# ScalarE copies the turned weights ahead of the convolution's work in a time slot

**Trace summary.** How to read it: one execution, slowest core, us unless ns; L and a number is a source line. 1 busy time by engine, 2 the same in 40 slices (tenths; PEclk the granted TensorE clock), 3 DMA queues, 4 the chain that set the end, 5 groups by cost and what they waited for, 6 DMA issues and landing times.

```text
span 2054.3 us, 31573 instructions; the slowest of 8 cores (2046.4 to 2054.3 us)
## 1 busy us (share of the span) xinstructions
PE 1943.4 (95%) x12520; PEld 1019.9 (50%) x12520; DVE 736.1 (36%) x1416; ACT 363.5 (18%) x815; POOL 178.5 (9%) x198
## 2 busy tenths in 40 slices
PE   2499999999999999999799999999999999999998
PEld 1465556554555555434455454545444454545443
DVE  3425668752122221212511505143341515142327
ACT  2316445441111111001410000000000000000023
POOL 3002122010001000000000000000000000000000
PEclk9999999999999999999799999999999999999999
DMA  9719255263555655596335535346274445355324
GB/s 214 142 28 154 29 67 71 32 78 50 62 62 64 76 76 81 134 187 82 62 42 82 83 41 83 50 74 83 44 100 59 68 59 82 42 83 67 58 62 164
DMA packets 210311, 163.19 MB, mean 79 GB/s; under 512 B 15540, under 2 KB 194422, under 8 KB 206264
## 3 DMA queue, kind: packets, MB, share of 16 engines
q0 software_dynamic: 200448, 123.74, 44.8%
q1 hardware_dynamic: 9720, 37.43, 5.6%
HBM read 274.79 MB, written 14.03 MB: 141 GB/s over the span
## 4 chain that ended last, share of the span: by engine, by line
PE 92%; DVE 3%; DMA 3%; issue 2%; ACT 1%; SPq 0%; DVEq 0%; ACTq 0%; POOLq 0%
PE psum L483 77%; PE psum L570 10%; DMA arena<-w_o 2%; DVE arena L1058 1%; PE psum L516 1%; PE psum L654 1%; DMA arena<-hsel 1%; DVE arena L1277 1%; PE psum L494 1%; PE psum L626 1%; PE psum L643 1%; ACT arena L921 0%; PE psum L783 0%; DVE arena L1062 0%; DVE arena L1190 0%
## 5 line engine op out<-in xcount | busy, mean ns | idle before, releaser
L483 PE MATMUL psum<-arena 128*128 128x512 bf16 (+3 forms) x9744 | 1610.9, 328 | 7.7 <-DMA arena<-w_o 4.9
L483 PEld LDWEIGHTS psum<-arena 128*128 128x128 bf16 x9744 | 824.2, 98 | 793.0 <-issue 18.3
L1306 DVE TENSOR_TENSOR arena<-arena,psum 128x512 bf16<-128x512 f32 x132 | 73.1, 554 | 613.3 <-PE psum L483 613.3
L1312 DVE TENSOR_TENSOR arena<-arena,psum 128x512 f32<-128x512 f32 x360 | 246.3, 687 | 74.9 <-PE psum L483 74.1
L570 PE MATMUL psum<-arena 128*128 128x512 bf16 x1024 | 240.8, 383 | 0.0
L997 ACT ACTIVATE arena<-psum 128x512 f32<-128x512 f32 x132 | 64.9, 491 | 896.0 <-PE psum L483 896.0
L570 PEld LDWEIGHTS psum<-arena 128*128 128x128 bf16 x1024 | 97.0, 99 | 99.6 <-issue 4.3
L1251 DVE TENSOR_TENSOR arena<-arena,psum 128x512 f32<-128x512 f32 (+1 forms) x48 | 26.6, 554 | 251.9 <-PE psum L483 251.9
L966 ACT ACTIVATE arena<-psum 128x512 f32<-128x512 f32 (+1 forms) x96 | 47.1, 491 | 322.0 <-PE psum L483 321.4
L391 POOL DMA_DIRECT2D arena<-w_g x22 | 25.2, 1146 | 690.5 <-PE psum L483 690.5
L391 POOL DMA_DIRECT2D arena<-w_in x38 | 39.5, 1047 | 519.7 <-PE psum L483 360.2
(11 more groups left out here) (134 smaller groups left out, 745.3 us busy)
## 6 DMA issues: line engine op xcount, KB each, us to landing
arena<-w_in POOLq DMA_DIRECT2D x22, 1024.0 KB, 17.2
arena<-w_g POOLq DMA_DIRECT2D x22, 1024.0 KB, 10.1
arena<-w_u POOLq DMA_DIRECT2D x22, 1024.0 KB, 14.3
arena<-w_d POOLq DMA_DIRECT2D x22, 1024.0 KB, 8.1
arena<-x_ext SPq DMA_DIRECT2D x19, 1024.0 KB, 10.5
arena<-w_in POOLq DMA_DIRECT2D x16, 768.0 KB, 10.7
arena<-w_o POOLq DMA_DIRECT2D x8, 1024.0 KB, 30.7
y<-arena SPq DMA_DIRECT2D x8, 1024.0 KB, 3.9
```

What stands on the lines that cost most here:

```text
L483: ins = e.matmul(out, lhsT=l, rhs=r, start=(k == 0), stop=(k == last))
L1306: e.tensor_tensor(out=guT[j % 2][:, mi, r0:r0 + n], in0=sgl[it % NSG][:, 0:n], in1=bank(gate_bank[it] + 1)[:, 0:n], op=ALU.mult).then_inc( ...
L1312: e.tensor_tensor(out=hs, in0=hs, in1=bank(down_bank[g]), op=ALU.add).then_inc(v_dn, 1)
```

**Starting point.**

- time, median of 3: 2057.47 us (2055.82 to 2433.6)
- the profiled execution: 2055.8 us
- its span on the slowest core (1): 2054.3 us
- TensorE busy: 1943.4 us (95%)
- VectorE busy: 736.1 us
- ScalarE busy: 363.5 us

**Reference program.**

```
xn = rms_norm(x, g_mix)
b_gate, c_gate, h_conv, q, k, v, gate_c, gate_a = split(xn @ w_in)
u = c_gate * h_conv
conv_out = w[0]*u[t-2] + w[1]*u[t-1] + w[2]*u[t]
y_conv = (b_gate * conv_out) @ w_conv_out
p = softmax(q k^T / 8 + rel_bias, with a sink, over a window of 128)   # 16 query heads, 4 kv heads
y_attn = (p @ v) @ w_attn_out
h = x + (sigmoid(gate_c)*y_conv + sigmoid(gate_a)*y_attn) @ w_o
y = rms_norm(h + (silu(hn @ w_gate) * (hn @ w_up)) @ w_down, g_final),   hn = rms_norm(h, g_ffn)
```

**Change tried.** In ScalarE's program the call of `turned` moves from behind the convolution's step of the slot to ahead of it. The same instructions run, with the same waits. The functions called are unchanged.

```diff
                     elif t % 5 == 0 and t >= 5:
                         queries(t // 5, 2)
+                if t % 2 == 0 and s % 2 == 1 and 0 <= (s - 3) // 2 < NP // 2:
+                    turned((s - 3) // 2)
                 if t >= NQS:
                     conv((t - NQS) // 13, (t - NQS) % 13)
                 if t % 2 == 0:
-                    if s % 2 == 1 and 0 <= (s - 3) // 2 < NP // 2:
-                        turned((s - 3) // 2)
                     if s < NP:
                         weights(s)
```

**Effect.** Faster: a run takes 0.83% less time than it did.

The changed kernel takes 2039.43 us, the median of 5 runs, against 2056.76 us: ratio 0.9917, 95% interval [0.9903, 0.9931]. That is 17.3 us faster by the medians, about 0.8%. In some executions of either kernel the cores of one die ran longer at a lower granted clock (2433.6 us before, 2129.22 us after), and every ratio here leaves such runs out.

A forecast was written before the change was run, and what follows sets the result against it. TensorE was taken to set the pace: 13.6 us of waits plus about 4 us of slow groups, at most 17.6 us, less 2 us for hidden VectorE waits, gives 15.6 us, 2057.5 to about 2042 us, range 2036 to 2056.

The forecast's parts named there:

- The tap holds the copy, and the copy holds TensorE, in four slots: Output matmuls wait for ScalarE's copy behind a tap needing a same-slot u, in four slots; 13.6 us in 9 waits.
- Four waits of 3.3 us make 13.2 us: TensorE's waits for the copy in steps 5 and 11 of a chunk: 13.2 us, nearly all of the 13.6.
- The forecast's sum: On TensorE's path: 13.6 us of waits plus about 4 us of slow groups, less 2 us, making 15.6 us.
- Slow groups, about 4 us over three or four stalls: TensorE's half groups after stalls run slow, granted clock 0.97; 1.1 to 1.4 us each, about 4 us in all.
- The 2.87 us: Time of TensorE's half group after the stall shown in the timeline, set against a usual 1.73 us.
- Take off 2 us for waits on VectorE that the stalls hid: Waits on VectorE hidden by TensorE's stalls would appear after the change; 2 us taken off the gain.
- The delay to the factor copies costs nothing: The change adds about 1 us of delay to the factor copies, which have slack.
- The forecast way to 2067 us: Factor copies and exponentials start 1.0 us later in some ten slots; nearly full VectorE delivers weights late, TensorE waits: 2067 us.
- The main term: TensorE's output matmuls waiting for ScalarE's copy of the turned weights, held behind the tap: 13.6 us in 9 waits.

**Why the prediction was right, and where its terms were off.**

Main cause, shown: ScalarE does its program strictly in order. In four time slots of the mixed stage (steps 5 and 11 of a convolution chunk, where these fall on a slot with a copy) the convolution's tap, ScalarE's first product with the gated input u, waited for a u that VectorE forms late in the same slot. The copy of the turned (transposed) attention weights, whose data was ready some 3 to 4 us before, stood behind it (in the longest of the four the transposes ran from 375.02 to 375.41 us and the copy began at 379.27 us). TensorE, whose output matmuls (weights times values) read the copy, waited 2.79, 2.77, 3.28 and 2.79 us for it. With the copy ahead of the tap these waits are gone (13.6 to 1.9 us in all), and by the starts of the output matmuls that gave 12.3 us. Moving the copy in those four slots alone gave 2039.94 us, as the whole change; moving it in the other twenty of the 24 slots alone gave 2055.74 us, as the kernel before (2056.32 us). The Trainium skill (PSUM — Partial Sum Buffer, section Engine vs sequencer instructions) also says that ScalarE's queue is first in, first out. The trace agrees, with the copy starting at 379.27 us, behind a tap that sat idle 3.55 us, and at 0.46 us after its releaser once it stands first.

Second cause, shown: behind three of the four stalls, on the slowest core, TensorE ran for a while at 1.2 GHz in place of 2.4 GHz (a granted clock of 0.86 over 12 us each). With the stalls filled with 96 matmuls whose results are overwritten, and the copy no earlier, the clock stayed at 1.00 and the kernel took 2051.56 us against 2056.32 us. That is 4.8 us (2.7 to 6.6 us by the interval), of which the traces give 4.4 us to the clock; the traces before and after the change give it 4.5 us. The Trainium skill (TensorE: Matmul & The Clock Gate, section What's actually happening) says that a gate halves the array's clock when the array has been idle and gives it back when it is busy. The trace agrees behind three stalls, with half-group matmuls of up to 634 ns before and none over 379 ns after the change; behind the second stall, of 2.77 us, the clock did not fall.

The steps of the prediction:

- "The tap holds the copy, and the copy holds TensorE, in four slots": right, down to the number of slots.
- "Four waits of 3.3 us make 13.2 us": over by 1.6 us. The longest wait was taken for all four; the other three are 2.8 us, and the four make 11.6 us. The forecast's sum then took in all nine waits, 13.6 us, where 11.7 us went. The other 1.9 us of the 13.6 us have other causes and stayed: in three slots the sample's exponential (L931) stands ahead of the copy on ScalarE, and in two slots of the queries' part TensorE's group between turning and output is a short one of 128 columns, 1.06 us, about as long as the copy itself.
- "Slow groups, about 4 us over three or four stalls": three stalls, 4.5 us by the traces and 4.4 to 4.8 us by the run with the stalls filled. The 2.87 us is a length in the timeline, where a half group at full clock has 1.89 us; 1.73 us is its share of the chain, and the two were mixed, so that group was slow by 1.0 us and not 1.1 us. The output matmuls just ahead of the slow half groups were slow too (0.87 to 1.01 us in place of 0.61 us), and they were left out.
- "Take off 2 us for waits on VectorE that the stalls hid": this step failed. No such wait appeared. In the changed kernel TensorE is busy 60.00 of 60 us in two of the four windows from 240 to 480 us, and VectorE, 51.10 us in its fullest, keeps up.
- "The delay to the factor copies costs nothing": right; with the copy first only in the twenty other slots, where all of the factor copies and none of the late taps are, the ratio to the kernel before was 0.9998 [0.9988, 1.0008]. The forecast way to 2067 us, later factor copies and exponentials that make a nearly full VectorE late, had no part that came true. The exponentials stand behind both the copy and the convolution's work in either kernel, so the change could not put them later by 1 us, and VectorE was busy 30 to 50 of 60 us in these windows, which is not nearly full.

The mechanism was right; that the number came within 3 us is in part luck, as the errors offset one another. The sum was 13.6 + 4 - 2 = 15.6 us. By the rows it should have been 11.7 us of waits, 4.5 us of clock and nothing taken off, 16.2 us, to which the stalls add 0.6 us that no wait record shows. The measured gain is 17.3 us by the medians and 16.8 us in the stage. So 1.9 us too much in the waits nearly made good the 2 us that was taken off without a row that asked for it. 2042 us was forecast and 2039.43 us measured; 0.7 us of the distance is the kernel before, 2057.5 us in the forecast and 2056.76 us when measured again.

The main term also works in the other direction: with the copy put a further 1.0 us later in the four slots the kernel took 2063.25 us, 6.9 us slower; the waits grew by 3.9 us, and the slow work behind the stalls by as much, as the clock fell further behind the first stall and now behind the second too.

**What to carry to other kernels.**

On an in-order engine that serves the bottleneck, put what the bottleneck needs first ahead of anything that waits for a third engine in the same slot; here only those slots paid, and they can be told by which producers run in the same slot. Count the stalls one by one and read each length, rather than multiply the longest. When a stall of TensorE is removed, look at the granted clock around it too: here it added over a third to what the stalls themselves gave. And when the profile shows the slowest core, look at the others before taking its events for those of the kernel: the slow stretch behind the first stall was there on two cores of eight.

**What the runs showed of the hardware that was not expected.**

Equal stalls had unequal prices, and the length of the stall does not settle which. In the kernel before, all eight cores have the first stall at 2.79 or 2.80 us. The work behind it, up to the next output matmuls, took 11.42 and 11.49 us on cores 1 and 7 and 10.1 us on the other six. With the copy moved only in the twenty slots that do not matter, it was cores 3 and 6 that lost (11.74 and 11.55 us), with the same stall of 2.79 us. The second stall, 2.77 to 2.79 us, lowered the clock on no core of either kernel, and the fourth, 2.79 us, on all of them.

The cores that lose time behind the first stall are thus others in another run. In both traces the slowest core is one of them, so a profile of the slowest core shows an event that six cores of eight do not have.

When each stall was 1.0 us longer, the second went on core 1 from no price to 2.7 us, and the first from 1.33 to 2.65 us, while the third and fourth stayed at about 1.6 and 1.4 us. So 1.0 us more of stall cost between 0.7 and 3.7 us, the longer wait counted in. Cores 3, 5 and 6 still paid nothing behind the second stall and 2.8 us behind the third. What decides between these outcomes was not tested.
